# First-stage weights loaded and split by column chunk, the first tile projected beside them

**Profiler page.** One profiled execution on the slowest core, in us unless ns is written; L12 is line 12 of the kernel. 1 busy time (PEld: TensorE's weight loads), 2 busy tenths in 40 slices (PEclk: granted clock), 3 DMA queues, 4 the chain that ended last, 5 costly groups with the idle time before them and its releaser, 6 DMA issues. The chain is left out here.

```text
span 3932.4 us, 66218 instructions
## 1 busy us (share of the span) xinstructions
PE 3682.6 (94%) x19155; PEld 3048.6 (78%) x19156; DVE 2293.3 (58%) x4783; ACT 1213.2 (31%) x2704; POOL 1538.5 (39%) x1253
## 2 busy tenths in 40 slices
PE   5999999999999497999994999999999999999998
PEld 4888888888888386888883778888788888888886
DVE  4666666666565684566668645452636466453674
ACT  4333333333333242222222222323232232233332
POOL 1222222323232100000001656665667677666553
PEclk9999999999999698999995999999999999999999
DMA  3000010000010103333333756664656677554664
GB/s 126 31 23 32 21 32 21 32 21 32 21 32 16 66 27 124 129 128 133 128 116 121 239 170 193 183 212 122 199 151 204 179 219 225 177 176 140 193 202 112
DMA packets 174472, 463.03 MB, mean 118 GB/s; under 512 B 17920, under 2 KB 29124, under 8 KB 173896
## 3 DMA queue, kind: packets, MB, share of 16 engines
q1 hardware_dynamic: 144024, 362.77, 27.2%
q0 software_dynamic: 30400, 99.68, 10.6%
HBM read 341.25 MB, written 121.67 MB: 118 GB/s over the span
## 5 line engine op out<-in xcount | busy, mean ns | idle before, releaser
L2102 DVE CAST w_hi<-w_raw 128x2048 fp32r<-128x2048 f32 x192 | 297.8, 1551 | 661.2 <-ACTq L2250 346.6
L2306 PE MATMUL e_bank<-w_hi,e_xT_hi 128*128 x1520 | 615.5, 405 | 44.5 <-DVE w_lo L2104 22.7
L2308 PE MATMUL e_bank<-w_hi,e_xT_lo 128*128 x1520 | 603.8, 397 | 0.0
L2307 PE MATMUL e_bank<-w_lo,e_xT_hi 128*128 x1520 | 603.4, 397 | 0.0
L754 PE MATMUL a_bank<-a_w_hi,a_xT_hi 128*128 128x512 f32 (+1 forms) x1280 | 498.3, 389 | 36.9 <-DVE a_xT_lo L545 36.9
L2104 DVE TENSOR_TENSOR w_lo<-w_raw,w_hi 128x2048 fp32r<-128x2048 f32 x192 | 512.0, 2666 | 6.6
L756 PE MATMUL a_bank<-a_w_hi,a_xT_lo 128*128 128x512 f32 (+1 forms) x1280 | 483.8, 378 | 0.0
L755 PE MATMUL a_bank<-a_w_lo,a_xT_hi 128*128 128x512 f32 (+1 forms) x1280 | 480.9, 376 | 0.0
L2306 PEld LDWEIGHTS e_bank<-w_hi,e_xT_hi 128*128 128x128 f32 x1520 | 288.6, 190 | 121.5 <-issue 58.8
L2166 POOL DMA_INDIRECT x_dram<-ys,icol x95 | 248.4, 2614 | 266.5 <-ACTq L2253 252.9
L2308 PEld LDWEIGHTS e_bank<-w_hi,e_xT_lo 128*128 128x128 f32 x1520 | 288.0, 189 | 68.3
(11 more groups left out here) (408 smaller groups left out, 6814.4 us busy)
## 6 DMA issues: line engine op xcount, KB each, us to landing
w_raw<-in_w_gate SPq DMA_DIRECT2D x64, 1024.0 KB, 5.6
w_raw<-in_w_up SPq DMA_DIRECT2D x64, 1024.0 KB, 6.2
w_raw<-in_w_down SPq DMA_DIRECT2D x64, 1024.0 KB, 5.6
a_x<-in_x SPq DMA_DIRECT2D x32, 512.0 KB
m_x<-in_x SPq DMA_DIRECT2D x32, 512.0 KB, 4.7
x_dram<-m_x SPq DMA_DIRECT2D x32, 512.0 KB, 2.6
xn_dram<-m_xn SPq DMA_DIRECT2D x32, 512.0 KB, 2.9
w_raw<-x_dram SPq DMA_DIRECT2D x32, 512.0 KB, 5.3
```

The lines of the kernel that those rows point to most:

```text
L2102: V.tensor_copy(w_hi[:, part, :], raw[r][:]).then_inc(w_hi_ready, 1)
L2306: nc.tensor.matmul(out[:], lhs_hi[:, k, :], hi, start=k == 0, stop=False)
L2307: nc.tensor.matmul(out[:], lhs_hi[:, k, :], lo, start=False, stop=False)
L2308: ins = nc.tensor.matmul(out[:], lhs_lo[:, k, :], hi, start=False, stop=k == blocks - 1)
```

**Old kernel.**

| what | value |
|---|---|
| time, median of three runs | 3936.08 us |
| profiled execution: its time, its span | 3935.1 us, 3932.4 us |
| busy: TensorE, VectorE, ScalarE, GpSimd | 94%, 58%, 31%, 39% |
| mean granted TensorE clock | 0.967 |

**Reference program.**

```python
h = rmsnorm(x, norm_mix_g[l])
z = h @ w_in[l]                 # (4096 x 1024) @ (1024 x 2312), float32
aq, ak, av, su, cq, ck, cv, ci, cf, co, gu, gv = jnp.split(z, split_idx, axis=-1)
...                             # attention, S5, mLSTM, gating unit
mix = jnp.concatenate([y_a, y_b, y_c, y_d], axis=-1)
x = x + mix @ w_out[l]
x = x + hier_moe(rmsnorm(x, norm_ffn_g[l]), ...)
```

**Patch.** The pieces go column chunk by column chunk (for each of the five chunks, all eight row blocks: 40 pieces of 512 or 264 columns). They are staged in `mix`, `ge`, `wT`, `cv` and `qk` instead of `z`. TensorE projects chunk n of tile 0 as soon as the pieces of chunk n are split. The eviction of tile 0's transposes stands behind the eighth piece on ScalarE and VectorE, and ScalarE evicts the first three chunks of `z` between the conversions, chunks 3 and 4 after them. The mask of `sgu_w` stays behind the pieces.

```diff
@@ -278,10 +278,9 @@
                  (causal, io["causal"]), (mask_even, io["mask_first"]), (mask_odd, io["mask_odd"]), (sel, io["sel"]), (half, io["half"]), (slotmask, io["slotmask"])]
         ALL_IN = 16 * len(LOADS)
 
-        QUARTER = ZW // 4
-        pieces = [(k, h * QUARTER) for k in range(KD) for h in range(4)]
-        staging = [z[:, h * QUARTER:(h + 1) * QUARTER] for h in range(4)] + [mix[:, 0:QUARTER]]
-        assert QUARTER <= 3 * GW
+        pieces = [(k, c, w) for c, w in ZCHUNKS for k in range(KD)]
+        flat = lambda a: a[:].rearrange("p h n -> p (h n)")
+        staging = [mix[:, 0:ZCHUNK], ge[:], flat(wT), flat(cv), flat(qk)]
         x_tiles = io["x"].rearrange("(t p) d -> t p d", p=P)
         u_tiles = u_dram.rearrange("(t p) d -> t p d", p=P)
         mix_tiles = mix_dram.rearrange("(t p) d -> t p d", p=P)
@@ -319,13 +318,13 @@
 
             sp.dma_start(g_mix[:], io["g_mix"]).then_inc(gain_in, 16)
             load_x(0)
-            for n, (k, c) in enumerate(pieces):
+            for n, (k, c, w) in enumerate(pieces):
                 if n == len(staging):
                     for dst, src in LOADS:
                         sp.dma_start(dst[:], src).then_inc(weights_in, 16)
                 if n >= len(staging):
                     sp.wait_ge(w_lo_ready, n + 1 - len(staging))
-                sp.dma_start(staging[n % len(staging)], io["w_in"][:, k, c:c + QUARTER])\
+                sp.dma_start(staging[n % len(staging)][:, 0:w], io["w_in"][:, k, c:c + w])\
                     .then_inc(piece_in[n % len(staging)], 16)
             load_x(1)
             with sp.Fori(0, TILES - 2) as t:
@@ -503,17 +502,20 @@
 
             def prologue():
                 square(0)
-                for n, (k, c) in enumerate(pieces):
+                for n, (k, c, w) in enumerate(pieces):
                     act.wait_ge(piece_in[n % len(staging)], 16 * (n // len(staging) + 1))
-                    nc.scalar.activation(w_hi[:, k, c:c + QUARTER], staging[n % len(staging)], ACT.Copy,
+                    nc.scalar.activation(w_hi[:, k, c:c + w], staging[n % len(staging)][:, 0:w], ACT.Copy,
                                          scale=g_mix[:, k:k + 1]).then_inc(w_hi_ready, 1)
-                act.wait_ge(weights_in, ALL_IN)
-                evac_xT(0)
+                    if n == KD - 1:
+                        act.wait_ge(weights_in, ALL_IN)
+                        evac_xT(0)
+                    elif k == KD - 1 and c >= ZCHUNKS[2][0]:
+                        evac_z(0, n // KD - 2)
                 act.wait_ge(xn_ready, 3)
                 square(1)
+                evac_z(0, 3)
                 act.wait_ge(w_lo_ready, len(pieces))
-                for n in range(len(ZCHUNKS)):
-                    evac_z(0, n)
+                evac_z(0, 4)
 
             run_slots(act, slot, prologue)
 
@@ -528,15 +530,6 @@
             dve.sem_inc(mask_kept, 1)
             dve.wait_ge(consts_set, 9)
             dve.wait_ge(gain_in, 16)
-
-            for n, (k, c) in enumerate(pieces):
-                dve.wait_ge(w_hi_ready, n + 1)
-                nc.vector.scalar_tensor_tensor(w_lo[:, k, c:c + QUARTER], staging[n % len(staging)], g_mix[:, k:k + 1],
-                                               w_hi[:, k, c:c + QUARTER], ALU.mult, ALU.subtract).then_inc(w_lo_ready, 1)
-            dve.wait_ge(weights_in, ALL_IN)
-
-            nc.vector.tensor_tensor(sgu_w[:], sgu_w[:], tri[:].unsqueeze(1).to_broadcast([P, HEADS, P]), ALU.mult)\
-                .then_inc(sgu_masked, 1)
 
             def evac_xT(t):
                 for k in range(2):
@@ -718,7 +711,16 @@
                 nc.vector.tensor_tensor(mx[:, GW:2 * GW].rearrange("p (h d) -> p h d", h=HEADS), hc[:],
                                         bc(hrs[:], DH), ALU.mult).then_inc(mix_ready, 1)
 
-            evac_xT(0)
+            for n, (k, c, w) in enumerate(pieces):
+                dve.wait_ge(w_hi_ready, n + 1)
+                nc.vector.scalar_tensor_tensor(w_lo[:, k, c:c + w], staging[n % len(staging)][:, 0:w], g_mix[:, k:k + 1],
+                                               w_hi[:, k, c:c + w], ALU.mult, ALU.subtract).then_inc(w_lo_ready, 1)
+                if n == KD - 1:
+                    evac_xT(0)
+            dve.wait_ge(weights_in, ALL_IN)
+
+            nc.vector.tensor_tensor(sgu_w[:], sgu_w[:], tri[:].unsqueeze(1).to_broadcast([P, HEADS, P]), ALU.mult)\
+                .then_inc(sgu_masked, 1)
             n = head(0, 0, 0, True, True)
             with dve.Fori(0, TILES // 2 - 2) as i:
                 tail(i * 2, n)
@@ -867,10 +869,10 @@
 
             def prologue():
                 transpose_x(0)
-                pe.wait_ge(w_lo_ready, len(pieces))
+                for n in range(len(ZCHUNKS)):
+                    pe.wait_ge(w_lo_ready, KD * (n + 1))
+                    project(0, n)
                 pe.wait_ge(sgu_masked, 1)
-                for n in range(len(ZCHUNKS)):
-                    project(0, n)
                 transpose_x(1)
 
             run_slots(pe, slot, prologue)
```

**Predicted.** TensorE was taken to bound the body; projecting beside the load, with the last split near 46.5 us and normalisation near 52.5, moved the transposes from 74.6 to about 53.5 us. The 21 us gained gave 3915 us, 3909 to 3925 in 8 of 10.

**After the run.** New time over old: 0.9957, so close to no change.

The changed kernel took 3920.54 us (median of 5 runs, 3917.34 to 3925.15) against 3936.08 us before (5 runs, 3931.96 to 3938.45): ratio 0.9957, 95% interval 0.9946 to 0.9968, so 12.6 to 21.3 us less. Its profiled execution took 3920.54 us, its span is 3918.6 us, 13.8 us shorter than before.

What follows compares the result with a forecast made beforehand.

Steps and rivals of the forecast that it cites:

- The new start of slot 0: End of the load phase: the second tile's transposes start at about 53.5 us instead of 74.6, 21 us gained.
- The load: Weight pieces before the body: 256 KB about 0.95 us each, last eight about 0.6, evictions about 1; last split near 46.5 us.
- TensorE between chunks: First tile's projection: 24 matmuls take about 7.8 us with 5 slow, against 7.6 loading; narrow chunk ends near 52 us.
- The strongest way to the other side: First tile's projection at 0.43 us a matmul throughout, ending at 66 us, still 8 us gained; slower overall given 0.02.
- The second tile's normalisation: Before slot 0: load issued behind the pieces, evictions ahead of its squares; normalisation ends near 52.5 us.
- the body is TensorE's own, so the gain arrives whole at the end: Body after the first 75 us: TensorE never rests and a barrier ends the stage, so all 21 us arrive: 3915 us.
- the forecast of 21 us: Whole kernel: transposes at about 53.5 instead of 74.6 us, 21 us gained, giving 3915 us.

**Why the prediction held, and which of its steps did not.**

The main cause of the gain is the overlap of the first tile's projection, 28 us of TensorE, with the load of the weights. With the new order and buffers but without the overlap the kernel took 3942.03 us, no less than before (3935.43); with it 3920.54 and, measured again, 3915.89 us.

- **The forecast was 3915 us, within 3909 to 3925 us; measured were 3920.54 us.** Direction, mechanism and range held. The gain was 15.5 us instead of 21.

- **The new start of slot 0.** The second tile's transposes, after which slot 0 begins, were expected near 53.5 us and start at 54.05 us (74.59 before). That it came within 0.6 us is in part luck: the normalisation of the second tile, which they wait for, was forecast to end at 52.5 and ended at 53.95 us, because the load was late, while the forecast had a further 1 us between it and the transposes without a reason and the measured kernel 0.1 us.

- **The load was mis-sized.** Pieces of 256 KB were costed by their bytes at 0.95 us, those of 132 KB at 0.6, and the evictions of the transposes inside the ring at 1 us in all; the last split was to end at 46.5 us. (The base was read a little low: 27 pieces from 15.72 to 44.8 us are 1.08 us each, not 1.05.) Measured: the 27 pieces from the sixth to the 32nd, these evictions included, took from 14.64 to 42.13 us, 1.02 us each, and the last eight 5.9 us, 0.74 each; the last split ended at 48.06 us, 1.6 later than forecast and 3.3 later than before. A piece of 11% fewer bytes took nearly as long to land: 3.6 us before, 3.4 to 3.7 in the changed kernel. DMA rows of the changed kernel (0 to 48 us; count, KB each, median us to landing):

```profile
mix<-in_w_in SPq DMA_DIRECT2D x7, 256.0 KB, 3.4
...
wT<-in_w_in SPq DMA_DIRECT2D x6, 256.0 KB, 3.7
```

  In the middle of the load the queue moved 290 GB/s before and 262 in the changed kernel (the last number of each row):

```profile
20.00:30.00 10.00, 0.00 (x0) 0.00 (x0) 7.41 (x10) 7.51 (x10) 0.00 (x0) 1.00 0.91 290
20.00:30.00 10.00, 10.00 (x37) 7.97 (x36) 7.21 (x12) 6.80 (x11) 0.00 (x0) 1.00 0.85 262
```

  A ring of five buffers turns once per landing, conversion and split, so pieces that carry less and land no sooner lower its rate. With the same order and buffers but the projection and the evictions of `z` behind the load, the rate was 261 GB/s, so these do not cause it, and the last split ended at 47.09 us; with them beside the load it ended between 47.81 and 48.46 us in three profiles. Their share of the delay is thus about 1 us at most, as far as single profiles tell: two profiles of the old order differ by 1.8 us (44.80 and 42.98 us). What the evictions of the transposes cost was not tried.

- **TensorE between chunks.** Each chunk was expected to be slow for its first 5 us, about 7.8 us long. Only the first was: it began at 19.00 us and its starts were 0.43 us apart until 23.83, then 0.23. The waits of 1.46 and 2.29 us ahead of the later chunks cost no pace in this execution (in the second profile of the same kernel the clock did fall to half at 42.69 us, after a wait of 1.89 us, with no effect on slot 0, as the normalisation ended later); the chunk that began at 42.19 us ended its 24 matmuls by 48.0 us, 5.9 us. At full pace a chunk is shorter than its loading (8.1 us, from 34.06 to 42.19), so TensorE waited for the load, and the narrow chunk ended at 51.3 us, expected near 52, in spite of the late split. The strongest way to the other side that was named, half pace throughout, did not occur. On half pace itself the Trainium skill, TensorE: Matmul & The Clock Gate, section "Part 1: The HAM clock gate (the "warmup" mystery)", says that the throttled state is the default and activity releases it, with matmuls of 512 columns 426.7 ns apart while cold. The trace agrees: 0.43 us apart after the idle time.

- **The second tile's normalisation.** It was to end at 52.5 us, 6.0 us after the last split, and ended 5.9 us after it (53.95 us): this step held, and only the split it hangs on was late. It ends last, 2.6 us behind the narrow chunk where 0.5 was forecast, and TensorE waits 2.74 us for it. That wait is followed by a stretch at half clock from 54.57 to 57.98 us, and slot 0 took 39.5 instead of 38.8 us: 0.7 us that the prediction did not have.

- **The step that failed: the body is TensorE's own, so the gain arrives whole at the end.** TensorE is indeed busy 99% of the body in both kernels. But of the 20.2 us at slot 0, 14.6 were left at the end of the stage in the profiled execution. Slots take 38.7 us, or 40.3 when the clock falls to half for 3.41 us, and 11 were long instead of 8: 3 x 1.6 = 4.8 us, and with the 0.7 of slot 0 the 5.5 that are missing. The number of such slots is not fixed by the kernel: the same changed kernel profiled again had 9 and ended the stage 19.3 us earlier than the kernel before; with the overlap taken out there were 11 all the same. With half a chunk's projection (12 matmuls of 512 columns) put into the 2.9 us of small matmuls that stand ahead of every such fall, no slot of the kernel before and only the first of the changed one was long, and the two kernels were 18.8 us apart (3928.37 and 3909.58 us). The change thus costs the body nothing by another way, in the executions profiled. Whether it makes the falls more frequent, or whether 8 against 11, 11 and 9 is chance, is not shown, and what decides their number in one execution stays open.

- **The size of the gain.** Without the falls it is about 18 us: 18.8 by the two medians, 17.7 by their ratios, 18.2 at slot 0. With them it was 15.5 us in the first measurement and 19.5 in the second. Part of the 20.5 us between the transposes of the first pair of profiles was a slow load of the kernel before, whose last split ended at 44.80 us there and at 42.98 in the other profile of the old order (the one with the small matmuls broken up, the load unaltered); the forecast of 21 us was built on the slow one.

**What to carry to other kernels.**

A gain at the start of a stage that one engine fills passes through it, but the engine's own speed must be read too: busy share 99% says nothing of the clock, so list slot lengths and granted clock before a difference of a few microseconds is explained by the change. When work is moved beside a load, look for what now ends last: here it was no longer the projection but the next tile's load and normalisation, issued behind the last piece. Smaller pieces lower the rate of a ring of few buffers when their landing time stays: here from 290 to 262 GB/s.

**What the runs showed of the hardware.**

The granted clock fell to 0.50, the 1.2 GHz level, with no idle time on TensorE: in all four profiles with the old slot order each of the 39 falls in the body began 17.8 to 18.5 us into a slot, just as 2.9 us of small matmuls (4 to 128 rows, 65 to 128 columns) had ended at 17.9 us, lasted 3.41 us and cost the slot 1.6 us. 12 matmuls of 512 columns put between them, 2.8 us, left no such fall in any later slot of the two profiles with it, and cost 0.2 us a slot for a reason that was not tried.

The granted clock reads 1.00 over the first 5 us of matmuls after the start although they run at half pace, in the kernel before as in the changed one: the record of the clock begins only at its first rise, 51.39 us before and 23.85 us after, and the spacing of the matmuls changes at that moment. For work before that, the pace tells the clock and the column does not.
